# Differential and softmax attention: ScalarE's copy of the transposed probabilities placed ahead of the exponentials of the same step, value units placed behind the transposes

### What is the reference?

```python
# differential attention, 4 heads, two maps of 64 dimensions each
s1 = einsum("bqhd,bkhd->bhqk", q1[:, qs:qe], k1[:, :qe]) * scale
s2 = einsum("bqhd,bkhd->bhqk", q2[:, qs:qe], k2[:, :qe]) * scale
p1 = softmax(where(mask, s1, NEG_INF)); p2 = softmax(where(mask, s2, NEG_INF))
outs.append(einsum("bhqk,bkhd->bqhd", p1 - lam * p2, v[:, :qe]))
# dsa_attention ("A" in the kernel), 4 heads of 128: softmax over the chosen keys
s = einsum('bthd,btkhd->bthk', qb, ks) * HEAD_DIM ** -0.5
p = softmax(where(valid[:, :, None, :], s, -inf))
return einsum('bthk,btkhd->bthd', p, vs)
```

### Which lines change?

ScalarE's loop of each stage calls `tr_evac` at the head of a pass and no longer behind the exponentials. In TensorE's loop of differential attention `value_unit` and `value_tokens` stand at the end of a pass, behind the transposes and the product with the values. No instruction is added or taken away.

```diff
--- before.py
+++ after.py
@@ -516,6 +516,8 @@
 
             steps = STEPS["diff"]
             for i in range(len(steps) + LAG + 1):
+                if 3 <= i < len(steps) + 3:
+                    tr_evac("diff", i - 3, steps[i - 3][1] + 1)
                 if i < len(steps):
                     w = (steps[i][1] + 1) * P
                     act.wait_ge(sems["sc_max"], i + 1)
@@ -528,8 +530,6 @@
                     value_ev((i + 1) // 2)
                 if i in (1, 3, 5, 6):
                     value_tokens_ev(i // 2)
-                if 3 <= i < len(steps) + 3:
-                    tr_evac("diff", i - 3, steps[i - 3][1] + 1)
                 j = i - LAG
                 if 0 <= j < len(steps) and steps[j][1] == TT - 1:
                     h = steps[j][0]
@@ -785,6 +785,8 @@
             steps = STEPS["A"]
             b = BASE["A"]
             for i in range(len(steps) + PIPE):
+                if 2 <= i < len(steps) + 2:
+                    tr_evac("A", i - 2, steps[i - 2][1] + 1, 2)
                 if i < len(steps):
                     w = (steps[i][1] + 1) * P
                     act.wait_ge(sems["sc_max"], b + i + 1)
@@ -792,8 +794,6 @@
                         act.wait_ge(sems["tr_mm"], b + i - 1)
                     f(APR[:, i % 2, 0:w], PB[i % 2][:, 0:w], ACT.Exp, bias=nmax(i), accum_out=psum_of(i))\
                         .then_inc(*A.inc("sc_exp"))
-                if 2 <= i < len(steps) + 2:
-                    tr_evac("A", i - 2, steps[i - 2][1] + 1, 2)
                 if i == 2:
                     gate(29)
                 if i == 3 or i == 4:
@@ -1733,10 +1733,6 @@
                         if m:
                             last.then_inc(*T.inc("sc_mm"))
                         free[b] = ("sc_exp", 2 * (i + 1))
-                if i in (1, 3, 5):
-                    value_unit((i + 1) // 2)
-                if i in (1, 3, 5, 6):
-                    value_tokens(i // 2)
                 if 3 <= i < len(steps) + 3:
                     j = i - 3
                     pe.wait_ge(sems["prob"], j + 1)
@@ -1760,6 +1756,10 @@
                             last.then_inc(*T.inc("pv_mm"))
                     if t == TT - 1:
                         free[b] = ("od_ev", h + 1)
+                if i in (1, 3, 5):
+                    value_unit((i + 1) // 2)
+                if i in (1, 3, 5, 6):
+                    value_tokens(i // 2)
 
 
             alpha, beta = (lambda p, t: KK[:, p, tile(t)]), (lambda p, t: AG[:, p, tile(t)])
```

### What did one profiled run look like?

How to read it: one execution, slowest core, us unless ns; L and a number is a source line. 1 busy time by engine, 2 the same in 40 slices (tenths; PEclk the granted TensorE clock), 3 DMA queues, 4 the chain that set the end, 5 groups by cost and what they waited for, 6 DMA issues and landing times.

```text
span 2296.9 us, 31733 instructions
## 1 busy us (share of the span) xinstructions
PE 2155.3 (94%) x13158; PEld 1741.5 (76%) x13158; DVE 1051.4 (46%) x1452; ACT 598.6 (26%) x1185; POOL 1191.5 (52%) x660
## 2 busy tenths in 40 slices
PE   6998788898999999998997999999999989999999
PEld 4775676777888888875676788888877768888887
DVE  6886555714532032466997542023335665320320
ACT  2234433212321021212334321012135552210210
POOL 4661005562566676652442366666654435666665
PEclk9999999899999999998998999999999999999999
DMA  5321002231233333221221133333322212333332
GB/s 192 92 74 37 3 23 66 92 92 47 74 93 99 95 97 100 93 83 37 65 65 37 46 93 96 96 99 93 101 78 69 62 42 80 92 101 93 100 93 90
DMA packets 49658, 182.58 MB, mean 79 GB/s; under 512 B 5504, under 2 KB 5632, under 8 KB 49280
## 3 DMA queue, kind: packets, MB, share of 16 engines
q1 hardware_dynamic: 49248, 179.10, 25.3%
q10 hardware_dynamic: 288, 1.77, 0.2%
HBM read 178.75 MB, written 2.10 MB: 79 GB/s over the span
## 4 chain that ended last, share of the span: by engine, by line
PE 83%; DVE 10%; ACT 3%; issue 3%; POOL 1%; DMA 0%; ACTq 0%; DVEq 0%; SPq 0%; POOLq 0%
PE PB L1614 23%; PE PB L1615 23%; PE PB L1617 23%; PE PB L1578 10%; DVE AR L899 5%; ACT AR L418 2%; PE PB L1671 2%; PE PB L1581 2%; DVE AR L902 1%; DVE HN L902 1%; DVE SM L1377 1%; DVE AR L1380 1%; POOL WL L409 1%; DVE AR L906 1%; PE PB L1596 1%
## 5 line engine op out<-in xcount | busy, mean ns | idle before, releaser
L1615 PE MATMUL PB<-AR_r,WL 128*128 128x512 f32 (+1 forms) x2520 | 967.8, 386 | 0.0
L407 POOL TENSOR_SCALAR WH<-W 128x1024 fp32r<-128x1024 f32 x328 | 356.4, 1087 | 1067.5 <-PE PB L1617 776.3
L409 POOL TENSOR_TENSOR WL<-W,WH 128x1024 fp32r<-128x1024 f32 x328 | 835.2, 2546 | 27.3
L1617 PE MATMUL PB<-AR_r,WH 128*128 128x512 f32 (+1 forms) x2520 | 610.0, 384 | 0.0
L1615 PEld LDWEIGHTS PB<-AR_r,WL 128*128 128x128 f32 x2520 | 476.6, 189 | 98.2 <-issue 5.5
L1617 PEld LDWEIGHTS PB<-AR_r,WH 128*128 128x128 f32 x2520 | 466.5, 188 | 93.5
L1614 PE MATMUL PB<-AR_r,WH 128*128 128x512 f32 (+1 forms) x1304 | 494.6, 383 | 4.7 <-POOL WL L409 4.7
L1614 PE MATMUL PB<-HN_r,WH 128*128 128x512 f32 x1216 | 487.8, 401 | 0.6 <-POOL WL L409 0.4
L418 ACT ACTIVATE AR<-AR 128x512 f32<-128x512 f32 (+4 forms) x278 | 161.4, 617 | 753.4 <-DVE AR L902 666.9
L1578 PE MATMUL PB<-AR 64*64 64x64 f32 (+5 forms) x4736 | 264.5, 255 | 45.0 <-issue 12.5
L902 DVE SCALAR_TENSOR_TENSOR AR<-PB,AR 128x512 f32<-128x512 f32 (+3 forms) x153 | 99.0, 647 | 417.5 <-PE PB L1617 364.6
(11 more groups left out here) (103 smaller groups left out, 1045.4 us busy)
## 6 DMA issues: line engine op xcount, KB each, us to landing
W<-weights_in SPq DMA_DIRECT2D x328, 512.0 KB, 3.6
C<-constants_in SPq DMA_DIRECT2D x1, 2784.0 KB, 16.5
H<-x_in SPq DMA_DIRECT2D x4, 512.0 KB, 6.7
h_out<-H SPq DMA_DIRECT2D x8, 256.0 KB, 4.6
AR<-mem_in ACTq DMA_DIRECT2D x1, 1024.0 KB, 4.8
V<-vectors_in ACTq DMA_DIRECT2D x1, 703.0 KB, 4.3
C<-constants_in SPq DMA_DIRECT2D x1, 68.0 KB, 3.3
```

What stands on the lines that cost most here:

```text
L407: pool.tensor_scalar(WH[:, u % 2, :], w, 1.0, 1.0, ALU.mult, ALU.mult).then_inc(sems["w_round"], 1)
L409: pool.tensor_tensor(WL[:, u % 2, :], w, WH[:, u % 2, :].bitcast(F32), ALU.subtract)\
L1615: pe.matmul(out, ll, rh, start=False, stop=False)
L1617: ins = pe.matmul(out, lhs(k)[0], rhs(k)[0], start=False, stop=stop and k == KT - 1)
```

### How long did it take before?

| | |
|---|---|
| time, median of 3 runs | 2301.01 us (2300.11 to 2304.34) |
| profiled execution: its own time | 2298.75 us |
| profiled execution: span | 2296.9 us |
| mean granted TensorE clock | 0.978 |
| PE busy | 2155.3 us (94%) |
| DVE busy | 1051.4 us (46%) |
| ACT busy | 598.6 us (26%) |
| POOL busy | 1191.5 us (52%) |
| chain that ended last | PE 83%, DVE 10%, ACT 3%, issue 3%, POOL 1% |

### What did the forecast say?

TensorE was taken to set the pace, idling in attention for ScalarE's copy out of the one transpose bank. Gains of 5.5 us (differential) and 4 (A), 9.5 in all, from 2301.0 gave 2291.5 us, 2287.5 to 2297.0 8 times in 10.

### Faster or slower?

About level: a run takes 0.22% less time than it did.

| | before | changed |
|---|---|---|
| time, median of 10 runs | 2301.94 us (2298.38 to 2304.34) | 2297.12 us (2294.04 to 2304.43) |
| ratio, 95% interval | | 0.9978 [0.9968, 0.9988] |
| profiled execution: own time, span | 2298.75, 2296.9 us | 2298.79, 2297.0 us |
| mean granted TensorE clock | 0.978 | 0.978 |

The kernel became faster by 4.8 us, half of the 9.5 us that were forecast; the interval is 2.8 to 7.4 us. The two profiled executions happen to be equally long, so the reading goes by stage, not by span.

The account below looks back on a forecast made before the run.

Parts of the forecast that it names:

- The copy first frees the bank, and adds no new wait: Both attention stages: ScalarE's copy, put before the exponentials, adds only its own duration (0.28 us at 203.59); next transposes find the bank free.
- The value units, moved behind the transposes, let the first copy run beside TensorE work, which removes the 2.41 us idle: Differential attention: the first copy runs beside 5 us of TensorE work, which should remove the 2.41 us idle at 187.81.
- 5.5 us for differential attention: Differential stage: 5.5 us counted as won, from 7.4 us that TensorE lost in 8 waits before a transpose.
- in every step: Attention stages: TensorE sets the pace but stands still in every step, its listed waits ending on ScalarE's copy.
- 4 us for A: Softmax stage A: 4 us counted as won of 9.7 us lost in 8 waits; VectorE's wait is close behind.
- counted nothing either way: TensorE's clock, granted at 0.72 and 0.83 in the differential and A stretches: no gain or loss counted for it.
- The exponentials are delayed by the copies ahead of them: Both stages: 29 copies at 0.28 to 0.6 us delay rows, up to 12 us, half on chain; 2307 us; slower 0.04.

### Why was the prediction half right, and where its sum failed?

The prediction gave 2291.5 us (2287.5 to 2297.0) and the kernel took 2297.12. The direction was right, the size was not: 4.8 us gained instead of 9.5. The main cause of the shortfall is the moved value units, which were booked as part of the gain. They cost 3 to 4 us: with the copies alone the kernel gained 7.8 us (2293.22 against 2301.03), with the units moved as well 4.8, and with the units alone moved it lost 3.9 (2304.97 against 2301.03). The main cause of the gain that was measured is the copy in attention A, 6.3 us in the traces; most of that came through TensorE's clock, which the prediction put at nothing.

- **"The copy first frees the bank, and adds no new wait": right.** TensorE's waits for ScalarE fell from 10.6 us to 0.3 in differential attention. The copies alone, with the value units left in place, made the kernel 7.8 us faster (ratio 0.997 [0.9958, 0.9982]).
- **"The value units, moved behind the transposes, let the first copy run beside TensorE work, which removes the 2.41 us idle": wrong, and the step that failed.** With the copies first and the units left in place, that wait was gone already (what was left there was 0.61 us, for the exponentials), since the copy is done before the next transposes anyway. What the units had covered was VectorE: the mask, the maxima and the normalisation that the transposes need. Moved behind the transposes, they leave TensorE idle for 2.0 and 2.5 us ahead of work that was ready, and over the stage its waits for VectorE's normalisation came to 10.3 us, where 10.6 us of waits for ScalarE had stood. Moving them alone made differential attention 3.5 us longer (72.35 us against 68.85), and the kernel 3.9 us slower (ratio 1.0012 [1.0, 1.0023]). On top of the copies they cost 5.5 us of the stage (71.81 against 66.33), half of it idle time of TensorE and half longer busy time at a lower granted clock (0.88 against 0.92). Three kernels whose code for this stage is the same gave 68.49, 68.57 and 68.85 us, so these differences are clear of its scatter.
- **What made the longer of these waits so long: GpSimd.** Once a unit is used, GpSimd splits the weights of a later one, and VectorE's scaling of the second map then took 1.95 us instead of 0.48, ending 0.2 us behind GpSimd's subtraction. The kernel before shows the same row at 1.84 us, hidden behind a value unit; I had it before me and did not ask what hid it. With the moved units kept and GpSimd's next split held back, the scaling took 0.48 us, the wait 1.01 instead of 2.47, and the stage was 2.9 us shorter, at a granted clock of 0.95 instead of 0.88; the time of the whole kernel did not show it (5.0 us gained against 4.8). The Trainium skill, "SBUF — State Buffer", section "SBUF: two separate sides", says that a VectorE operation in a two-port mode and a GpSimd operation exclude each other for a whole instruction, and that the one that starts first goes first. The trace agrees as far as it goes: GpSimd's subtraction began at 190.09 us and the scaling at 190.69, which then took 1.95 us instead of 0.48. That the scaling runs in such a mode is not shown by any run here.
- **5.5 us for differential attention: mis-sized even without the units.** The copy alone won 3.1 us of the stage (2.6 us of the time, ratio 0.9988 [0.9977, 0.9999]). With the waits for ScalarE gone, 7.2 us of waits for VectorE's normalisation stood there, where the sum had taken back 5.5 of the 7.4 us that it read there. Nor did TensorE stand still "in every step": in the kernel before, the transposes at 206.19 and at 209.46 us followed the work ahead of them without a wait.
- **4 us for A: too small.** The stage is 6.3 us shorter in the four kernels that have this copy first, and as long as before to 0.01 us in two that do not. With only this copy moved, the kernel was 6.9 us faster (ratio 0.9967 [0.9956, 0.9978]). The term that was put at nothing is the clock, for which the prediction "counted nothing either way": TensorE's idle time in A fell by 1.1 us, its busy time for the same work by 5.2 (27.26 to 22.03), as the granted clock went from 0.83 to 0.97. Filling idle time of the kernel before with products that nobody reads shortened A by 1.3 us although TensorE had more to do, so the clock is a cause, not only a companion. Of the waits by themselves, one head that ran at the full clock in both kernels took 7.55 us instead of 8.28; for the three heads of the cut that makes some 2 us, an estimate. So the 4 us booked for shorter waits were too many, and the clock, worth the other 4 us by the same estimate, more than made up for it; that the figure for A was only 2.3 us off is luck. The exact division stays open: in every run with the copy first, the shorter waits and the higher clock came together.
- **"The exponentials are delayed by the copies ahead of them", the way to a slower kernel: did not happen.** In two of the four steps of a late head the exponentials still began 0.3 and 1.1 us after ScalarE was free, waiting for the maxima; in the other two they came straight behind the copy, and TensorE's waits for ScalarE in the stage were 0.3 us in all. The 29 copies counted for it are 27 in the code: 13 in differential attention and 14 in A stand ahead of exponentials.

The errors have opposite signs. Forecast by stage, 5.5 and 4 us; in the traces, 3.0 lost and 6.3 won, 3.3 in sum, against 4.8 measured (2.8 to 7.4).

The Trainium skill, "TensorE: Matmul & The Clock Gate", section "What's actually happening", says that a gate sets the clock by how busy the engine has been recently. The kernel before with its idle time in A filled agrees, with 6.8 us at half the clock in A instead of 17.1. In differential attention of the kernel before, the clock fell to half at 203.7 us behind waits of 0.5, 0.2, 0.7 and 1.2 us, which were all its idle time since the last value unit.

### What carries over to other kernels?

A wait that ends last hides the one behind it: before booking idle time as a gain, look up when the next condition of the same instruction came true. Large independent work on the bottleneck engine belongs ahead of the instruction that waits longest for another engine, and a stall of another engine that costs nothing today (here the scaling of 1.84 us) names what it covers. Where TensorE alternates between short bursts and waits, cost its busy time at both clock levels.

### What did the hardware show that was not expected?

- The clock in A followed the kernel's pattern closely: 17.1 us at half the clock in each of three kernels with the copy last and nothing filled in, 6.8 us in each of four with it first, wherever the stage began. In the recurrence, which was the same in all, the stretches at half the clock fell differently each time, and its length lay between 117.0 and 120.8 us in eight profiles. The two do not go together (13.7 us at half the clock in the shortest, 10.2 in one of 119.2 us), so what lengthens it is open. A difference of 3 us there says nothing of a change elsewhere.
- VectorE's `TENSOR_SCALAR` between SBUF operands stands still while GpSimd subtracts, and the profile counts the stall as busy time: 0.48 against 1.95 us for 128x384, 0.35 against 0.86 to 0.90 for 128x128. The row maxima, which read PSUM, kept their length beside the same subtraction (0.49 us for two of 128x128, at 190.10 us).
